# Small decode and memory products cut into pieces between the tiles of the gate units, in a one-layer hybrid decoder step on eight cores

## The chip, the cores and the metric

The kernel runs as one program on the 8 cores of one Trainium2 chip. Cores 0 to 3 are one die, cores 4 to 7 the other. Each core computes its own block of 128 prompt tokens and one decode sequence of 4 tokens; no core waits for another. The metric is the device time of the slowest core, in microseconds (us), lower is better.

## What is computed

One trunk layer: an mLSTM matrix memory and a forgetting attention (FoX) side by side, merged by sigmoid gates, then a SwiGLU feed-forward and a gated input embedding. The change concerns three parts of it. The memory (`q`, `k`, `v` of 4 heads of 128):

```
s = einsum('bhtd,bhsd->bhts', q, k) * w_intra
num = w_inter * einsum('bhtd,bhde->bhte', q, c_st) + einsum('bhts,bhse->bhte', s, v)
den = w_inter * einsum('bhtd,bhd->bht', q, n_st) + sum(s)
h = num / maximum(abs(den), exp(-m_t))
c_new = decay * c_st + einsum('bhs,bhsd,bhse->bhde', w_s, k, v)
```

the decode attention over 4 cached pages of 128 tokens (8 heads of 64, 4 query tokens):

```
lp = einsum('bthd,bshd->bhts', q, kp) * F_SCALE + f_new - f_past
ln = einsum('bthd,bshd->bhts', q, k) * F_SCALE + f_new - f_new
p = softmax(concatenate([lp, ln]))
y = einsum('bhts,bshd->bthd', p[past], vp) + einsum('bhts,bshd->bthd', p[new], v)
```

and the merge:

```
hm = rmsnorm(y_m, g_mh) * sigmoid(m_o)
a = hm @ w_pa
b = y_f @ w_pb
x + (sigmoid(ga) * a + sigmoid(gb) * b) @ w_out
```

## The kernel before, in words

Each core has 132 columns of its own (128 prompt tokens and 4 decode tokens). Its weights come as a stream of 512 KB pieces, and TensorE takes them as **units**. A unit of the later part is 8 tiles (matmuls) of 128x128 float32 weights against 132 columns, written to one of three PSUM banks (`unit_bank`) in turn and copied out by VectorE. In a profile each float32 matmul is two records.

One list, `STEPS` (made by `_steps`, line 157), holds the order of everything: the units in stream order, the loads of pieces, and small steps hung behind a unit by `put`. Every engine walks this same list and does its own share of each step, so the list is each engine's program order.

- `mo` (4 units), `ga` and `gb` (8 each): output and merge gates, 8 tiles a unit, `own_unit` (line 1211, its matmul is L1216).
- `pb` and `pa` (8 each, 4 tiles a unit): the projections of the attention output `yf` and of the memory output `hb`. `pb` comes first: its copy-out writes `merged` (L1030); `pa` writes `part` and adds it to `merged` (L1032, L1034). `pa` waits for `hm_done`, `pb` for `yf_done`.
- `out`, `pj`, then the feed-forward and the embedding gate (`g`, `u`, `dn`, `pg`).

Small steps between the gate units, each a block on TensorE in the order before: `mvalues` behind ga2 (per head 4 products, L1442 to L1445, two of them of 4 columns, then the sums of the denominator, L1447), `msum` behind ga6 (L1453), `mstate` behind gb0 (the new memory, L1461), `slogits` behind gb1 (decode logits, 8 products of 512 columns, L1405 and L1408, and short ones), `sturn` behind gb3 (transposes, L1418), and `svalues` behind gb5 and gb6 (decode values, 20 records each, of 8 columns, L1427 and L1428). VectorE makes what they need: `mden` (a maximum and a reciprocal, L1166 and L1167), `mnum` (`hb`, L1171), `lf` (the copies `lf_tok`, L1131, from the page gather `kvg`, whose indirect DMAs POOL issues at L695) and the new memory itself (`cnew`, L1186). In `lf`'s case the copies stand behind the eight `cnew` instructions of `mstate` in VectorE's order. The weight pieces run up to 11 ahead of their use: slot by slot, SyncE loads a piece when the unit that used the slot last is done.

Of the kernel before, what the change touches and what calls it, by code (L numbers as in the profile page):

```python
# [62 lines left out]
def _stream():  # L63
# [93 lines left out]
def _steps():  # L157

    after = {}

    def put(unit, *steps):
        after.setdefault(UNIT[unit], []).extend(steps)

# [25 lines left out]
    put(("gb", 3), ("sturn", 0))  # L189
    put(("gb", 5), ("svalues", 0))  # L190
    put(("gb", 6), ("svalues", 1))
    put(("gb", 5), ("sig", 1))
    put(("gb", 7), ("sig", 2))
# [47 lines left out]
def program(nc, a, o):  # L241

    ctx = ExitStack()
    with ctx:
# [393 lines left out]
        def _(pool):  # L638
# [36 lines left out]
            for kind, i in STEPS:  # L675
# [34 lines left out]
                elif kind == "mstate":  # L710

                    pool.wait_ge(e_done, 2)
                    pool.wait_ge(ms_mm, 1)
                    own.step(nc.gpsimd.tensor_tensor(kTm[:], mko[:], E[:, :, P - 1:P].to_broadcast([P, HM, DM]), ALU.mult))
                    nc.gpsimd.tensor_tensor(kw_s[:], mk_s[:], E_s[:, :, DS - 1:DS].to_broadcast([DS, HM, DM]), ALU.mult).then_inc(kwf_done, 1)
                    pool.wait_ge(kwf_done, 1)
                elif kind == "unit":
                    what, c = UNITS[i][:2]
                    if what == "out":
                        square(c, c)  # L720
                    elif what == "dn":
                        square(c, KC + c)
                    elif what == "u":
                        out_wait(pool, "u", c)
                        pool.wait_ge(silu_done, c + 1)
                        nc.gpsimd.tensor_tensor(hid[:, c], zg[:, c % 2], zu[:, c % 2], ALU.mult).then_inc(hid_done, 1)  # L726

        @block.scalar
        def _(act):
# [28 lines left out]
            for kind, i in STEPS:  # L758
# [54 lines left out]
                elif kind == "slogits":  # L813
                    act.wait_ge(sl_max, 1)
                    nc.scalar.activation(px[:], LP[0:HF * DS, 0:PAST + DS], ACT.Exp, bias=s_max[:, 1:2], accum_out=s_max[:, 2:3]).then_inc(sl_exp, 1)
# [6 lines left out]
                elif kind == "mvalues":  # L822
# [39 lines left out]
        def _(dve):  # L862
# [103 lines left out]
            def evac(n):  # L966
# [57 lines left out]
                elif what in ("mo", "ga", "gb"):  # L1024
                    if (what, c) == ("mo", 0):
                        unit_wait(dve, "mks", 1)
                    nc.vector.tensor_tensor(z[:, zrow(what, c)], cols, rB[:, PW:], ALU.mult).then_inc(unit_out, 1)
                elif what == "pb":
                    dve.wait_ge(sig_done, 2 + c // (KC // 2))
                    nc.vector.tensor_tensor(merged[:, c], cols, z[:, zrow("gb", c)], ALU.mult).then_inc(unit_out, 1)  # L1030
                elif what == "pa":
                    nc.vector.tensor_tensor(part[:, n % 2], cols, z[:, zrow("ga", c)], ALU.mult).then_inc(unit_out, 1)  # L1032
# [22 lines left out]
            for kind, i in STEPS:  # L1055
# [77 lines left out]
                elif kind == "slogits":  # L1133
                    dve.wait_ge(sl_mm, 1)
                    own.step(nc.vector.tensor_reduce(s_max[:, 0:1], LP[0:HF * DS, 0:PAST + DS], AX.X, ALU.max))
# [17 lines left out]
                elif kind == "sturn":  # L1153
                    dve.wait_ge(st_mm, 1)
                    n = PAGES * HF * DS
                    nc.vector.tensor_copy(pT4[:].rearrange("p j m -> p (j m)"), T0[:, 0:n])
                    nc.vector.tensor_copy(pTn[:], T0[0:DS, n:n + HF * DS]).then_inc(st_done, 1)
                elif kind == "svalues":
                    dve.wait_ge(sv_mm, i + 1)
                    out = (SB, T1)[i][:, 0:WC * 2 * DS].rearrange("p (c j t) -> p c j t", j=2, t=DS)  # L1160
                    for j in range(2):
                        nc.vector.tensor_copy(yf[j * DH:(j + 1) * DH, 2 * i:2 * i + 2, P:], out[j * DH:(j + 1) * DH, 2 * i:2 * i + 2, j, :]).then_inc(yf_done, 1)
# [5 lines left out]
                elif kind == "mnum":  # L1168
                    dve.wait_ge(rden_done, 1)
                    for half in range(2):  # L1170
# [11 lines left out]
                elif kind == "mstate":  # L1182
                    dve.wait_ge(cn_mm, 1)
                    for banks, old, new, last in (((SB, T1), Cx, cnew, P - 1), ((L0, T0), stx, cnew_s, TO - 1)):
                        for h in range(HM):
                            nc.vector.scalar_tensor_tensor(out=new[:, h], in0=old[:, h], scalar=mB[:, h, 1, last:last + 1],  # L1186
                                                           in1=banks[h // 2][:, h % 2 * 256:h % 2 * 256 + DM + 1], op0=ALU.mult, op1=ALU.add).then_inc(cn_done, 1)
# [6 lines left out]
        def _(pe):  # L1194
# [16 lines left out]
            def own_unit(n, tiles, x, ready=None):  # L1211

                for k, (p, first) in enumerate(tiles):
# [5 lines left out]
                ins.then_inc(unit_mm, 1)  # L1219
# [21 lines left out]
            def unit(n):  # L1241
                what, c, r, pieces = UNITS[n]
                bank_wait(pe, n)
# [3 lines left out]
                elif what in ("fq", "mq", "mo", "ga", "gb"):  # L1247
                    if (what, c) == ("mo", 0):
                        pe.wait_ge(xg2_done, 1)
                    own_unit(n, [(pieces[0], k * P) for k in range(KC)], xg if n < START else xg2)  # L1250
# [52 lines left out]
            for kind, i in STEPS:  # L1303
                if kind == "x":
                    arrived(i)
                elif kind == "unit" and i >= PARTS:
# [5 lines left out]
                    elif i > PARTS + 1:  # L1312
                        unit(i)
                elif kind == "rturn":
# [82 lines left out]
                elif kind == "slogits":  # L1397

                    pe.wait_ge(lft_done, 1)
                    pe.wait_ge(later_done, 1)  # L1400
                    pe.wait_ge(qz_done, 1)
                    pe.wait_ge(cn_done, 2 * HM)
                    rows4 = HF * DS
                    for c in range(WC):
                        nc.tensor.matmul(LP[0:rows4, 0:PAST], qz[:, c].rearrange("p h t -> p (h t)"), kvg[:, :, c * PAGE:(c + 1) * PAGE], start=c == 0, stop=False)  # L1405
                    for j in range(PAGES):
                        first = (PAGES - 1 - j) * PAGE
                        nc.tensor.matmul(LP[0:rows4, 0:PAST], lf_tok[:, j].rearrange("p h t -> p (h t)"), later[:, first:first + PAST], start=False, stop=j == PAGES - 1)  # L1408
                    new = LP[0:rows4, PAST:PAST + DS]
                    for c in range(WC):  # L1410
                        nc.tensor.matmul(new, qz[:, c].rearrange("p h t -> p (h t)"), kT[:, c, SEQ:], start=c == 0, stop=False)
                    nc.tensor.matmul(new, sel_h[:].rearrange("p h t -> p (h t)"), nfs[:], start=False, stop=False)
                    nc.tensor.matmul(new, sel_t[:].rearrange("p h t -> p (h t)"), maskq[:], start=False, stop=True).then_inc(sl_mm, 1)
                elif kind == "sturn":
                    pe.wait_ge(sl_p, 1)
                    rows4 = HF * DS
                    for j in range(PAGES):
                        nc.tensor.transpose(T0[:, j * rows4:(j + 1) * rows4], px[:, j * PAGE:(j + 1) * PAGE], ident[0:rows4, 0:rows4])  # L1418
                    nc.tensor.transpose(T0[0:DS, PAGES * rows4:(PAGES + 1) * rows4], px[:, PAST:], ident[0:rows4, 0:rows4]).then_inc(st_mm, 1)
                elif kind == "svalues":  # L1420
# [3 lines left out]
                    for c in range(2 * i, 2 * i + 2):  # L1424
                        out = (SB, T1)[i][:, c * n:(c + 1) * n]
                        for j in range(PAGES):
                            nc.tensor.matmul(out, kvg[:, j, W + c * P:W + (c + 1) * P], pT4[:, j, c * n:(c + 1) * n], start=j == 0, stop=False)  # L1427
                        ins = nc.tensor.matmul(out, tok_s[:, c * P:(c + 1) * P], pTn[:, c * n:(c + 1) * n], start=False, stop=True)  # L1428
                    ins.then_inc(sv_mm, 1)
# [8 lines left out]
                elif kind == "mvalues":  # L1438
                    pe.wait_ge(dn_done, 1)
                    for h in range(HM):  # L1440
                        out = LP[:, h // 2 * 512 + h % 2 * TO:h // 2 * 512 + h % 2 * TO + TO]
                        nc.tensor.matmul(out[:, 0:P], mvo[:, h, 0:DM], sw[:, h], start=True, stop=False)  # L1442
                        nc.tensor.matmul(out[:, 0:P], Cx[:, h, 0:DM], qs[:, h, 0:P], start=False, stop=True)
                        nc.tensor.matmul(out[:, P:], mv_s[:, h, 0:DM], sw_s[:, h], start=True, stop=False)
                        nc.tensor.matmul(out[:, P:], stx[:, h, 0:DM], qs[:, h, P:], start=False, stop=True)  # L1445
# [3 lines left out]
                    ins.then_inc(mv_mm, 1)  # L1449
                elif kind == "msum":  # L1450
# [5 lines left out]
                elif kind == "mstate":  # L1456
                    pe.wait_ge(kwf_done, 1)
                    pe.wait_ge(msum_done, 1)
                    for banks, keys, values in (((SB, T1), kTm, mvo), ((L0, T0), kw_s, mv_s)):
                        for h in range(HM):  # L1460
                            ins = nc.tensor.matmul(banks[h // 2][:, h % 2 * 256:h % 2 * 256 + DM + 1], keys[:, h], values[:, h], start=True, stop=True)  # L1461
# [102 lines left out]
```

## Time and profile before

| | us |
|---|---|
| median of 3 runs | 551.82 (549.82 to 552.13) |
| the profiled execution | 551.71 |
| its span, slowest core (core 2) | 549.9 |
| spans of the 8 cores | 540.6 to 549.9 |
| PE busy in the span | 540.3 (98%) |

The profiled execution's time is 1.8 us above the span of its slowest core. A page's engines are PE (TensorE's matmuls), PEld (its weight loads), DVE (VectorE), ACT (ScalarE), POOL (GpSimd). A view by windows gives for each stretch of a core's span the busy time of each engine and the clock that was granted to TensorE in it, as a share of full speed: 1.00 is 2.4 GHz, 0.50 is 1.2 GHz.

### The profile page before, as it was taken

What the parts mean: (1) busy time and instruction counts of PE and PEld (TensorE: products, weight loads), DVE (VectorE), ACT (ScalarE), POOL (GpSimd) and SP (SyncE); (2) the same over time, 40 slices, a digit from 0 to 9 for tenths busy, and PEclk for the clock granted to TensorE, in tenths of its full rate; (3) what the DMA queues carried; (4) which work ended last, traced back from release to release, by engine and by line L of the source; (5) the groups of instructions that cost most, each with busy time, mean ns of one, the idle gap of its engine ahead of it and who ended that gap; (6) DMA issues with size and microseconds to landing.
All of it is one profiled execution on the core that took longest, in us unless ns stands there. A gap on an engine that the chain in (4) does not pass through costs nothing.

```text
span 549.9 us, 9296 instructions; the slowest of 8 cores (540.6 to 549.9 us)
## 1 busy us (share of the span) xinstructions
PE 540.3 (98%) x3994; PEld 516.2 (94%) x3994; DVE 188.6 (34%) x421; ACT 106.4 (19%) x159; POOL 74.6 (14%) x103
## 2 busy tenths in 40 slices
PE   6999999999999999999999999999999999999997
PEld 6999899999988888898999959999999999999997
DVE  3965336468824243232322522232111111100004
ACT  5823343031021120111110202011200000010011
POOL 4941001010001010000070000003011111101110
PEclk9998999999999999999997998888888888888889
DMA  8973302020242113151179925597777787777821
GB/s 222 316 216 103 111 2 77 1 76 1 81 117 77 39 39 114 39 174 57 41 205 325 339 105 159 159 296 243 245 241 237 249 241 242 249 241 241 251 79 41
DMA packets 26440, 86.48 MB, mean 157 GB/s; under 512 B 4480, under 2 KB 5644, under 8 KB 26400
## 3 DMA queue, kind: packets, MB, share of 16 engines
q1 hardware_dynamic: 25824, 83.78, 48.9%
q0 software_dynamic: 576, 2.11, 1.2%
q8 instruction: 32, 0.52, 0.4%
q14 instruction: 8, 0.07, 0.0%
HBM read 84.23 MB, written 1.65 MB: 156 GB/s over the span
## 4 chain that ended last, share of the span: by engine, by line
PE 96%; DVE 2%; DMA 1%; ACT 0%; issue 0%; SPq 0%; ACTq 0%
PE unit_bank L1216 43%; PE unit_bank L1258 25%; PE unit_bank L1228 6%; PE small_bank L1375 3%; PE unit_bank L1266 2%; PE logit_pair L1354 2%; PE logit_pair L1228 1%; PE turn_pair L1362 1%; PE logit_pair L1344 1%; DMA xraw<-in_xT 1%; PE logit_pair L1355 1%; PE small_bank L1385 1%; PE turn_pair L1216 1%; PE turn_pair L1228 1%; PE logit_pair L1216 1%; PE logit_pair L1405 1%
## 5 line engine op out<-in xcount | busy, mean ns | idle before, releaser
L1216 PE MATMUL unit_bank<-x5g,raw 128*128 128x132 f32 x832 | 112.2, 308 | 0.0
L1216 PEld LDWEIGHTS unit_bank<-x5g,raw 128*128 128x128 f32 x832 | 111.9, 221 | 0.0
L1258 PE MATMUL unit_bank<-wh,xh 128*128 128x256 f32 (+1 forms) x384 | 110.4, 288 | 0.0
L1258 PE MATMUL unit_bank<-wh,xl 128*128 128x256 f32 (+1 forms) x384 | 108.3, 282 | 0.0
L1258 PE MATMUL unit_bank<-wl,xh 128*128 128x256 f32 (+1 forms) x384 | 108.3, 282 | 0.0
L1258 PEld LDWEIGHTS unit_bank<-wh,xh 128*128 128x128 f32 x384 | 72.4, 189 | 0.1
L1258 PEld LDWEIGHTS unit_bank<-wl,xh 128*128 128x128 f32 x384 | 72.3, 188 | 0.0
L1258 PEld LDWEIGHTS unit_bank<-wh,xl 128*128 128x128 f32 x384 | 72.2, 188 | 0.0
L1216 PE MATMUL unit_bank<-hid,raw 128*128 128x132 f32 x352 | 47.8, 309 | 0.0
L1216 PEld LDWEIGHTS unit_bank<-hid,raw 128*128 128x128 f32 x352 | 47.7, 223 | 0.0
L1216 PE MATMUL unit_bank<-xg,raw 128*128 128x132 f32 x320 | 42.9, 297 | 0.1
L1216 PEld LDWEIGHTS unit_bank<-xg,raw 128*128 128x128 f32 x320 | 41.1, 207 | 0.9 <-issue 0.3
L661 POOL TENSOR_TENSOR wl<-raw,wh 128x1024 fp32r<-128x1024 f32 (+1 forms) x6 | 14.5, 2410 | 157.4 <-ACT wh L744 157.4
L1228 PE MATMUL unit_bank<-xh,wh 128*128 128x344 f32 (+1 forms) x72 | 23.6, 329 | 3.4 <-ACT xh L762 3.4
L1037 DVE TENSOR_TENSOR xres<-unit_bank,xres 128x132 f32<-128x132 f32 x16 | 4.7, 295 | 60.0 <-PE unit_bank L1216 60.0
L804 ACT ACTIVATE lg<-lg,nb 128x1024 f32<-128x1024 f32 x8 | 9.2, 1153 | 82.9 <-DVE nb L1114 82.9
L744 ACT CAST wh<-raw 128x1024 fp32r<-128x1024 f32 (+1 forms) x16 | 16.4, 1051 | 42.0 <-PE unit_bank L1266 27.8
L854 ACT ACTIVATE zg<-zg 128x132 f32<-128x132 f32 x22 | 6.9, 313 | 84.9 <-DVE zg L1045 84.9
L1228 PE MATMUL unit_bank<-xh,wl 128*128 128x344 f32 (+1 forms) x72 | 23.1, 322 | 0.0
L726 POOL TENSOR_TENSOR hid<-zg,zu 128x132 f32<-128x132 f32 x22 | 10.2, 465 | 89.2 <-DVE zu L1045 89.2
L1062 DVE TENSOR_TENSOR wl<-raw,wh 128x1024 fp32r<-128x1024 f32 (+1 forms) x10 | 17.4, 1739 | 13.6 <-ACT wh L744 13.6
L1228 PE MATMUL unit_bank<-xl,wh 128*128 128x344 f32 (+1 forms) x72 | 20.8, 326 | 0.0
(307 smaller groups left out, 696.6 us busy)
## 6 DMA issues: line engine op xcount, KB each, us to landing
raw<-in_stream SPq DMA_DIRECT2D x126, 512.0 KB, 4.6
xraw<-in_xT SPq DMA_DIRECT2D x8, 514.0 KB, 11.4
oraw<-in_stream SPq DMA_DIRECT2D x8, 512.0 KB, 8.3
nF<-scratch_fb SPq DMA_DIRECT2D x8, 512.0 KB, 3.8
raw<-in_w_fg SPq DMA_DIRECT2D x2, 544.0 KB, 6.8
mB<-scratch_mrows SPq DMA_DIRECT2D x1, 792.0 KB, 6.2
xg<-in_x_own SPq DMA_DIRECT2D x1, 528.0 KB, 3.3
xres<-in_x_own SPq DMA_DIRECT2D x1, 528.0 KB, 16.2
```

The source lines that it names most:

```text
L661: nc.gpsimd.tensor_tensor(wl[ORDER[p] % NW][:, 0:w], raw[slot(p)][:, 0:w], wh[ORDER[p] % NW][:, 0:w].bitcast(F32), ALU.subtract).then_inc( ...
L726: nc.gpsimd.tensor_tensor(hid[:, c], zg[:, c % 2], zu[:, c % 2], ALU.mult).then_inc(hid_done, 1)
L744: nc.scalar.copy(wh[ORDER[p] % NW][:, 0:w], raw[slot(p)][:, 0:w]).then_inc(w_hi, 1)
L804: nc.scalar.activation(lg[:], lg[:], ACT.Exp, bias=nb[:, i % 2:i % 2 + 1]).then_inc(exp_done, 1)
L854: nc.scalar.activation(zg[:, c % 2], zg[:, c % 2], ACT.Silu).then_inc(silu_done, 1)
L1062: nc.vector.tensor_tensor(wl[ORDER[i] % NW][:, 0:w], raw[slot(i)][:, 0:w], wh[ORDER[i] % NW][:, 0:w].bitcast(F32), ALU.subtract).then_inc( ...
L1216: ins = nc.tensor.matmul(bank(n)[:, 0:TO], whole(p)[:, first:first + P], x[:, k], start=k == 0, stop=k == len(tiles) - 1)
L1228: ins = nc.tensor.matmul(bank(n)[:, 0:hi - lo], s, m[:, k, lo:hi], start=k == 0 and j == 0, stop=k == KC - 1 and j == 2)
L1258: ins = nc.tensor.matmul(bank(n)[:, 0:w], s, m[:, cols], start=k == 0 and j == 0, stop=k == KC - 1 and j == 2)
L1266: ins = nc.tensor.matmul(bank(n)[0:SW, 0:w], x_dec[:, k], m[:, cols], start=k == 0 and j == 0, stop=k == KC - 1 and j == 1)
L1354: nc.tensor.matmul(L0[:], q, kT[rows, i // 2, 0:512], start=True, stop=True)
L1375: ins = nc.tensor.matmul(SB[:, 0:P], V[:, j, i // 2].rearrange("p s d -> p (s d)")[:, first:first + P], pT[:, j * P:(j + 1) * P], start=j ...
```

## The change

It adds steps that stand inside a unit (`put_at(unit, tile, ...)`: after so many of its tiles), cuts the small blocks into pieces, and places them so:

- `mvalues` 0 (the sums of the denominator) behind ga2; the four heads (`mvalues` 1 to 4) one by one in the middle and behind ga3 and ga4. `mden` in the middle of ga4, `mnum` behind it.
- `lf` and the first product of `slogits` in the middle of ga5; the other seven 512-column products one by one in the middle and behind ga5 to gb1, the short ones behind gb1; `msum` in the middle of ga6. The logits are written to `turn_pair` where they were in `logit_pair`, and `sturn` to `logit_pair`.
- `sturn` stays behind gb3; `svalues` becomes 8 pieces of 4 or 6 records behind gb4, then in the middle of and behind gb5, gb6 and gb7, the last behind pa0.
- `pa` runs ahead of `pb` (the two copy-outs change places), and `mstate` becomes 4 pieces behind pa1, pa3, pa5 and pa7. `svalues` ends ahead of it, since both use the same two banks.

The count of matmuls and their shapes stay as they were. The core of the diff:

```diff
-    for kind in ("pb", "pa"):
+    for kind in ("pa", "pb"):
...
+    def put_at(unit, tile, *steps):
+
+        inside.setdefault(UNIT[unit], []).append((tile, steps))
...
-    put(("ga", 3), ("mden", 0))
-    put(("ga", 4), ("mnum", 0))
-    put(("ga", 6), ("msum", 0))
-    put(("gb", 0), ("mstate", 0), ("lf", 0))
-    put(("gb", 1), ("slogits", 0))
-    put(("gb", 2), ("sig", 0))
...
+    put_at(("ga", 3), 4, ("mvalues", 1))
+    put(("ga", 3), ("mvalues", 2))
+    put_at(("ga", 4), 4, ("mvalues", 3), ("mden", 0))
+    put(("ga", 4), ("mvalues", 4), ("mnum", 0))
+    put_at(("ga", 5), 4, ("lf", 0), ("slogits", 0))
...
+    for n in range(4):
+        put(("gb", 4 + n), ("svalues", 2 * n))
+        if n < 3:
+            put_at(("gb", 5 + n), 4, ("svalues", 2 * n + 1))
...
+    put(("pa", 0), ("svalues", 7), ("sig", 2))
+    for n in range(4):
+        put(("pa", 2 * n + 1), ("mstate", n))
...
+        for tile, between in inside.get(n, ()):
+            steps.append(("tiles", (n, tile)))
+            steps += between
...
-            def own_unit(n, tiles, x, ready=None):
+            def own_unit(n, tiles, x, ready=None, upto=None):
 
-                for k, (p, first) in enumerate(tiles):
+                begin, end = done_tiles.get(n, 0), upto or len(tiles)
+                done_tiles[n] = end
+                for k, (p, first) in list(enumerate(tiles))[begin:end]:
...
-                ins.then_inc(unit_mm, 1)
+                if end == len(tiles):
+                    ins.then_inc(unit_mm, 1)
...
+                elif kind == "tiles":
+                    unit(*i)
...
                 elif kind == "mnum":
                     dve.wait_ge(rden_done, 1)
+                    dve.wait_ge(mv_mm, 2)
...
                 elif kind == "sturn":
                     pe.wait_ge(sl_p, 1)
+                    pe.wait_ge(msum_done, 1)
...
                 elif kind == "mstate":
...
+                        pe.wait_ge(yf_done, 4)
```

How TensorE's order moves behind ga2 (`unit_bank` rows are tiles of a gate unit; x8 is a whole unit, x4 half of one). Before, from the last tile row of ga2 to ga3:

```order
L1216 MATMUL unit_bank<-xg_182,raw_97 128x132 x8
L1442 MATMUL logit_pair<-sw,mvo 128x128
L1443 MATMUL logit_pair<-qs,Cx 128x128
L1444 MATMUL logit_pair<-sw_s,mv_s 128x4
L1445 MATMUL logit_pair<-qs,stx 128x4
...
L1447 MATMUL turn_pair<-dn,ones 128x264 x2
L1216 MATMUL unit_bank<-xg_182,raw_98 128x132 x8
L1216 MATMUL unit_bank<-xg_182,raw_99 128x132 x8
```

In the change, the same place:

```order
L1242 MATMUL unit_bank<-xg_182,raw_97 128x132 x8
L1477 MATMUL turn_pair<-dn,ones 128x264 x2
L1242 MATMUL unit_bank<-xg_182,raw_98 128x132 x4
L1483 MATMUL logit_pair<-sw,mvo 128x128
L1484 MATMUL logit_pair<-qs,Cx 128x128
L1485 MATMUL logit_pair<-sw_s,mv_s 128x4
L1486 MATMUL logit_pair<-qs,stx 128x4
L1242 MATMUL unit_bank<-xg_182,raw_98 128x132 x4
```

Four heads in a row have become one head between two half units, and the sums stand ahead of them.

The decode values on TensorE, before, from gb4 (raw_96) and gb5 (raw_97) to gb7 (raw_99):

```order
L1216 MATMUL unit_bank<-xg_182,raw_97 128x132 x8
L1427 MATMUL small_bank<-pT_162,kvg 128x8 x4
L1428 MATMUL small_bank<-pTn,tok_s 128x8
L1427 MATMUL small_bank<-pT_162,kvg 128x8 x4
L1428 MATMUL small_bank<-pTn,tok_s 128x8
L1216 MATMUL unit_bank<-xg_182,raw_98 128x132 x8
```

In the change:

```order
L1242 MATMUL unit_bank<-xg_182,raw_97 128x132 x4
L1461 MATMUL small_bank<-pT_162,kvg 128x8 x2
L1463 MATMUL small_bank<-pTn,tok_s 128x8
L1242 MATMUL unit_bank<-xg_182,raw_97 128x132 x4
L1461 MATMUL small_bank<-pT_162,kvg 128x8 x2
L1242 MATMUL unit_bank<-xg_182,raw_98 128x132 x4
```

Ten products in a row have become two or three between half units.

VectorE ahead of the first decode logits, before (with the semaphores that each instruction waits for):

```order
L1186 SCALAR_TENSOR_TENSOR cnew<-Cx,mB,small_bank 128x129 [waits cn_mm]
L1186 SCALAR_TENSOR_TENSOR cnew<-Cx,mB,small_bank 128x129
L1186 SCALAR_TENSOR_TENSOR cnew<-Cx,mB,turn_pair 128x129 x2
L1186 SCALAR_TENSOR_TENSOR cnew_s<-stx,mB,logit_pair 128x129 x2
L1186 SCALAR_TENSOR_TENSOR cnew_s<-stx,mB,turn_pair 128x129 x2
L1131 COPY lf_tok<-kvg 128x32 [waits pages_in]
```

In the change:

```order
L1187 RECIPROCAL dd<-dd 128x528 [waits dve_own]
L1046 TENSOR_TENSOR z<-unit_bank,rB 128x132 [waits unit_mm]
L1192 TENSOR_TENSOR hb<-logit_pair,dd 128x264 [waits mv_mm,rden_done]
L1192 TENSOR_TENSOR hb<-logit_pair,dd 128x264
L1150 COPY lf_tok<-kvg 128x32 [waits pages_in]
```

The copies that `slogits` waits for stand behind `mnum` now, and no longer behind the new memory.

## Rows read from the trace of the kernel before

**Rows 1.** All cores: span and mean granted clock.

```profile
core 0: 544.9 us, clock 0.922
...
core 2: 549.9 us, clock 0.915
core 3: 541.7 us, clock 0.926
...
core 6: 548.5 us, clock 0.908
core 7: 547.0 us, clock 0.913
```

**Rows 2.** The page, busy time, share of the span and instructions of each engine.

```profile
PE 540.3 (98%) x3994; PEld 516.2 (94%) x3994; DVE 188.6 (34%) x421; ACT 106.4 (19%) x159; POOL 74.6 (14%) x103
```

**Rows 3.** Waits of PE, core 2: in total, times, longest.

```profile
PE logit_pair L1405 <- DVE lf_tok L1131: 0.6, 1, 0.6
PE logit_pair L1453 <- ACT qs L828: 0.6, 1, 0.6
```

**Rows 4.** Windows of core 2: busy by engine, granted clock, DMA share, GB/s.

```profile
275.00:291.00 16.00, 15.94 (x145) 15.33 (x144) 4.17 (x13) 2.30 (x4) 10.54 (x12) 0.99 0.79 219
...
298.00:306.00 8.00, 8.00 (x37) 7.34 (x37) 0.37 (x2) 0.67 (x2) 0.00 (x0) 0.57 0.96 340
...
338.00:351.00 13.00, 13.00 (x83) 12.88 (x83) 1.84 (x8) 0.64 (x1) 0.00 (x0) 0.74 0.38 124
...
356.00:540.00 184.00, 184.00 (x1361) 184.00 (x1360) 27.81 (x95) 20.69 (x49) 23.20 (x52) 0.81 0.74 231
```

**Rows 5.** Timeline of PE, core 2, the two small blocks and the units behind them.

```profile
294.37 0.43 PE L1442 MATMUL logit_pair<-sw,mvo 128*128 128x128 f32 x2
...
295.00 0.42 PE L1444 MATMUL logit_pair<-sw_s,mv_s 4*128 4x4 f32 x2
...
300.47 2.11 PE L1447 MATMUL turn_pair<-dn,ones 128*128 128x264 f32 x4
...
336.23 0.95 PE L1427 MATMUL small_bank<-pT,kvg 128*128 128x8 f32 x8
...
338.73 3.60 PE L1216 MATMUL unit_bank<-xg,raw 128*128 128x132 f32 x16
```

**Rows 6.** Windows of core 6.

```profile
298.00:306.00 8.00, 8.00 (x45) 7.43 (x45) 2.30 (x3) 0.67 (x2) 0.00 (x0) 0.68 0.97 337
...
338.00:351.00 13.00, 13.00 (x70) 12.86 (x70) 1.25 (x6) 0.50 (x1) 0.00 (x0) 0.61 0.24 82
```

**Rows 7.** Windows of core 7.

```profile
306.00:338.00 32.00, 31.68 (x210) 24.17 (x208) 11.30 (x36) 6.44 (x10) 0.00 (x0) 0.91 0.56 196
338.00:351.00 13.00, 13.00 (x83) 12.88 (x84) 1.83 (x8) 0.64 (x1) 0.00 (x0) 0.74 0.40 138
```

**Rows 8.** Windows of core 0.

```profile
306.00:338.00 32.00, 30.90 (x220) 24.63 (x219) 10.19 (x39) 6.43 (x10) 0.00 (x0) 0.98 0.59 215
338.00:351.00 13.00, 13.00 (x98) 12.92 (x98) 2.71 (x11) 0.64 (x1) 0.00 (x0) 0.86 0.53 161
```

**Rows 9.** Window of core 3, instructions that write unit_bank or read it alone.

```profile
298.00:351.00 53.00, 35.19 (x300) 34.39 (x301) 6.85 (x24) 1.00 0.65 212
```

**Rows 10.** Timeline of PE, core 3: a gate unit between two small blocks, then units alone.

```profile
334.41 2.07 PE L1216 MATMUL unit_bank<-xg,raw 128*128 128x132 f32 x16
336.31 0.95 PE L1427 MATMUL turn_pair<-pT,kvg 128*128 128x8 f32 x8
...
340.71 7.36 PE L1216 MATMUL unit_bank<-yf,raw 128*128 128x132 f32 x64
347.91 7.71 PE L1216 MATMUL unit_bank<-hb,raw 128*128 128x132 f32 x64
```

**Rows 11.** The page gather, core 2: its DMA issues on POOL, and their landing.

```profile
L695 POOL DMA_INDIRECT kvg<-in_cache,gather x4: 933/936/1172, 275.8 to 279.8; - x4
...
DMA to landing us min/median/max: 12.0/16.1/18.8
```

More of the change, by code:

```diff
@@ L709, in _ @@
                     pool.wait_ge(em_done, 1)
-                elif kind == "mstate":
+                elif kind == "mstate" and i == 0:
                     pool.wait_ge(e_done, 2)
@@ L1182, in _ @@
                 elif kind == "mstate":
[L1183 to L1187, printed above, removed]
+                    dve.wait_ge(cn_mm, i + 1)
+                    old, new, last = ((Cx, cnew, P - 1), (stx, cnew_s, TO - 1))[i // 2]
+                    for j in range(2):
+                        h = i % 2 * 2 + j
+                        nc.vector.scalar_tensor_tensor(out=new[:, h], in0=old[:, h], scalar=mB[:, h, 1, last:last + 1],
+                                                       in1=(SB, T1, L0, T0)[i][:, j * 256:j * 256 + DM + 1], op0=ALU.mult, op1=ALU.add).then_inc(cn_done, 1)
                 elif kind == "sig" and i == 0:
@@ L1239, in arrived, with unit @@
                     window_part(n, k, (2,))
[L1241 removed]
+            def unit(n, upto=None):
                 what, c, r, pieces = UNITS[n]
[L1243 removed]
+                if n not in done_tiles:
+                    bank_wait(pe, n)
                 if what == "fk":
@@ L1249, in unit @@
                         pe.wait_ge(xg2_done, 1)
-                    own_unit(n, [(pieces[0], k * P) for k in range(KC)], xg if n < START else xg2)
+                    own_unit(n, [(pieces[0], k * P) for k in range(KC)], xg if n < START else xg2, upto=upto)
                 elif what in ("fv", "mk", "mv"):
@@ L1409, in _ @@
[L1409 to L1413, printed above, removed]
+                    old, new = TP[0:rows4, 0:PAST], TP[0:rows4, PAST:PAST + DS]
@@ new lines, in _ @@
+                    if i == 0:
+                        pe.wait_ge(lft_done, 1)
+                        pe.wait_ge(later_done, 1)
+                        pe.wait_ge(qz_done, 1)
+                        pe.wait_ge(den_abs, 2)
+                    if i < WC:
+                        nc.tensor.matmul(old, qz[:, i].rearrange("p h t -> p (h t)"), kvg[:, :, i * PAGE:(i + 1) * PAGE], start=i == 0, stop=False)
+                    elif i < WC + PAGES:
+                        j = i - WC
+                        first = (PAGES - 1 - j) * PAGE
+                        nc.tensor.matmul(old, lf_tok[:, j].rearrange("p h t -> p (h t)"), later[:, first:first + PAST], start=False, stop=j == PAGES - 1)
+                    else:
+                        for c in range(WC):
+                            nc.tensor.matmul(new, qz[:, c].rearrange("p h t -> p (h t)"), kT[:, c, SEQ:], start=c == 0, stop=False)
+                        nc.tensor.matmul(new, sel_h[:].rearrange("p h t -> p (h t)"), nfs[:], start=False, stop=False)
+                        nc.tensor.matmul(new, sel_t[:].rearrange("p h t -> p (h t)"), maskq[:], start=False, stop=True).then_inc(sl_mm, 1)
@@ L1437, in _ @@
                     ins.then_inc(ms_mm, 1)
-                elif kind == "mvalues":
+                elif kind == "mvalues" and i == 0:
                     pe.wait_ge(dn_done, 1)
[L1440 to L1445, printed above, removed]
                     for half in range(2):
@@ L1456, in _ @@
                 elif kind == "mstate":
[L1457 to L1461, printed above, removed]
+                    if i == 0:
+                        pe.wait_ge(kwf_done, 1)
+                        pe.wait_ge(msum_done, 1)
+                        pe.wait_ge(yf_done, 4)
+                    out = (SB, T1, L0, T0)[i]
+                    keys, values = ((kTm, mvo), (kw_s, mv_s))[i // 2]
+                    for j in range(2):
+                        h = i % 2 * 2 + j
+                        ins = nc.tensor.matmul(out[:, j * 256:j * 256 + DM + 1], keys[:, h], values[:, h], start=True, stop=True)
                     ins.then_inc(cn_mm, 1)
```

79 lines of the change are left out of this document (45 added, 34 removed).

## The prediction

> **What bounds the kernel now.** I read the spans of the cores first, since the slowest of the eight is the time; then the page's busy times, TensorE's waits, the granted clock window by window, and TensorE's timeline in the windows whose clock stood out.
>
> No core waits for another, yet the spans differ: core 2 ends at 549.9 us, core 6 at 548.5, core 7 at 547.0, core 0 at 544.9 and core 3 at 541.7; the three not shown end below core 0 [rows 1]. All run the same instructions. TensorE is busy for 98% of core 2's span [rows 2], and in the stretch that is changed it waits twice for 0.6 us [rows 3]. So neither a transfer nor another engine sets the end; what TensorE is given to do, and at which clock, does.
>
> The clock shows the difference. In 298 to 306 us core 2 was granted a mean of 0.57, and 0.74 in 338 to 351 [rows 4]. These are spells at 0.50, that is 1.2 GHz, between stretches at 0.81 or 1.00. The first begins after TensorE has worked since 294.37 on the heads of the memory values, half of whose products have 4 columns; the block ends with the sums at 300.47 [rows 5]. The others begin after a block of decode values, 8 columns each; the gate unit behind the first such block, at 338.73, took 3.60 us busy [rows 5], where core 3's took 2.07 [rows 10]. The same two stretches on core 6 show 0.68 and 0.61 [rows 6]; core 7 shows 0.74 in the second [rows 7], core 0 shows 0.86 [rows 8], and core 3 shows 1.00 from 298 to 351 [rows 9] and ends 8.2 us before core 2. The spans follow the spells.
>
> A second level is 0.81 of full speed: core 2 has it in 356 to 540 us, where units follow each other without small products [rows 4]; core 7's mean of 0.91 in 306 to 338 is made of 0.81 and 1.00 [rows 7].
>
> **The change part by part.**
>
> *Work.* No matmul is added or removed. Per core 16 gate units, 16 half units and the small products stay what they were; they are interleaved differently.
>
> *The 0.50 spells.* A stretch of d us at mean clock c does the work of c times d at full clock. Core 2 lost 8 x (1 - 0.57) = 3.4 us and 13 x (1 - 0.74) = 3.4 us, 6.8 together [rows 4]. Core 6 lost 13 x 0.39 = 5.1 us in the second stretch [rows 6]; in the first it would have been near 0.81 in any case, as core 7's die was, so I count 8 x (0.81 - 0.68) = 1.0. Core 7 lost 13 x 0.26 = 3.4 us [rows 7], core 0 lost 13 x 0.14 = 1.8 [rows 8]. Without the spells the cores end at 549.9 - 6.8 = 543.1 (core 2), 542.4 (core 6), 543.6 (core 7), 543.1 (core 0), and 541.7 (core 3), which had none. The slowest would be core 7 at 543.6: **6.3 us** less than 549.9.
> Will they go? The longest block without a gate tile in it falls from 6.1 us (294.37 to 300.47 [rows 5]) to one head, a quarter of that, 1.5 us; and a block of 20 decode-value records from 2.5 us (336.23 to 338.73 [rows 5]) to 4 or 6 records, 0.5 to 0.75 us. Between any two stand four tiles, 0.9 us. What happens at such a mix is not in the trace of before; the nearest is 275 to 291 us, where whole units alternate with small blocks, and the clock is 0.99 [rows 4]. From above, the bound is that nothing goes (0); from below, that all goes (6.3). I take 6.3, since the nearest row shows no spell.
>
> *Seams.* A gate unit between two small blocks takes 336.31 - 334.41 = 1.90 us, and in a run of units (347.91 - 340.71) / 4 = 1.80 us [rows 10]: 0.10 us for each small stretch that is entered and left. The stretch had 7 blocks that are touched (memory values, `msum`, `mstate`, `slogits`, `sturn`, two of decode values); it has 28 pieces now (5, 1, 4, 9, 1, 8). That is 21 more, at most 2.1 us. It may be 0, where the weight load of a piece's first product hides behind the tile ahead of it, or where a 512-column product hides its neighbour's. I take 1.0.
>
> *Waits on TensorE.* Both 0.6 us waits lose their cause: `msum` comes two half units and more behind `mnum`, and `lf_tok` no longer stands behind eight `cnew` instructions. What is late next: `lf_tok` stands behind `mnum` on VectorE, and `mnum` waits for the last head, while TensorE arrives half a unit (0.9 us) after that head. So the wait for `lf_tok` can stay in part. Between -1.2 us (both go) and 0 (what goes at one place comes back at the other); core 7, which I expect to be last, has little to gain here, so I take 0.
> The page gather is needed earlier than before: the memory block began at 294.4 [rows 5], the sums take 1.2 us at 0.81, and four heads with half a unit each 4 x (1.5 + 0.9), so at about 305 us. Its last DMA was issued at 279.8 and the slowest landed 18.8 us after its issue, so by 298.6 [rows 11]. That leaves 6 us, and costs nothing. Weight pieces are taken at the old rate, 11 slots ahead.
>
> *`pa` ahead of `pb`, and `mstate` behind it.* The same 16 half units; the addition to `merged` is now behind the last `pb`, as it was behind the last `pa`, so `out` begins after the same two VectorE instructions. `mstate`'s inputs are long ready. VectorE's `cnew` pairs and the last copies to `yf` stand between copy-outs that have three banks of slack. On SyncE the stores of the new memory stay at the last `pb`, which is now behind `pa`; the loads behind them wait for that unit anyway. Zero each, hidden behind the units.
>
> *The 0.81 spells.* Before, they fell differently on each core: core 0 had 0.98 in 306 to 338 us and core 7 had 0.91 [rows 7, 8], 2.9 us of lost work on core 7. In the new order the four units behind the memory values no longer stand together; gb2 to gb4 and the half units behind the decode values do. I take no change: between -2.9 us (core 7's spells in 306 to 338 go) and the price of the first rival.
>
> **Sum:** 543.6 + 1.0 = 544.6 us for the slowest core. The profiled execution's time is 1.8 us above its span, and it lies 0.1 us below the median of the runs shown, which I leave out. Forecast **546.4 us**, 5.4 us (1.0%) below 551.82.
>
> **The rivals.**
>
> *The clock is held at 0.81 through the whole stretch.* The blocks of near-idle products may be what let the clock return to 1.00: before 298 us core 2 was at 0.81 and then, on the cores without a 0.50 spell, at 1.00, just after the memory values. Spread out, they may no longer do so. Core 3 spent 35.2 us of gate, `pa` and `pb` instructions at 1.00 in 298 to 351 [rows 9]; at 0.81 they take 35.2 x (1/0.81 - 1) = 8.3 us more. If all 53 us stretched so, it would be 12.4. With 10 us core 3 ends at 541.7 + 10 + 1.0 = 552.7, a time of **554.5 us**, slower than before. It decides from the point where it eats core 3's 8.2 us of lead, less the seams: 7.2 / 0.235 = 31 us of the 53 at 0.81 instead of 1.00. Half of it (5 us) gives 541.7 + 5 + 1 + 1.8 = 549.5. For it: the stretch 356 to 540, which never leaves 0.81 on core 2. Against it: 275 to 291, where units alternate with small blocks at 0.99 [rows 4]. Chance 0.20, of which 0.06 for the full price.
> The Trainium skill, "TensorE: Matmul & The Clock Gate", section "Seeing it yourself", states that with three cores of a die on dense matmuls a current limit takes the whole die to 13/16 of the clock for as long as the load lasts; by that rule this rival would be the forecast, 554.5 us. The trace agrees on the level (0.81) and on 356 to 540, and differs for the mixed stretch, where core 3 has 1.00 from 298 to 351.
>
> *The 0.50 spells stay.* Pieces of 1.5 us with 0.9 us of tiles between them may still bring them, only at other places. If half of core 2's loss stays, 549.9 - 3.4 + 1.0 + 1.8 = 549.3 us; if all does, 552.7. For it: the spells differ from core to core under one program, so chance is in them, and one spell on one of eight cores is enough for 1.7 us. Against it: the mix of 275 to 291 us, without one [rows 4]. Chance 0.15.
>
> *A new wait.* If the page gather or a weight piece landed 8 us later than on core 2, TensorE would stand for what the 6 us do not cover and lose clock besides: 548 to 556 us. DMA share is 0.96 in 298 to 306 [rows 4], so it isn't excluded. Chance 0.05.
>
> **How the numbers follow.** Forecast 0.60, rivals 0.20, 0.15 and 0.05. A measurement of this kernel can tell about 0.5% from no change: below 549.06 us is faster, above 554.58 slower. Faster: the forecast's 0.60, 0.08 of the first rival, 0.06 of the second and 0.01 of the third, 0.75. Slower: the upper end of the first rival and of the third, 0.05. The rest, 0.20, is within. The range: downwards the seams at 0 and core 7's 0.81 spells shorter, where core 0 or 2 (543.1) becomes the last and its waits go, 543.1 - 1.2 + 1.8 = 543.7, and a little less for luck: 543.0. Upwards through half of the first two rivals, to 551.5. The forecast's own range is 543.0 to 548.5, its seams and waits at their bounds.
>
> **What would show each step.** Spells at 0.50 gone on all cores in 290 to 355 us, and the spans within about 3 us of each other: right; any spell at 0.50 there: the second rival. The first tile of `out` comes some 6 us earlier on core 2. The mean clock in 298 to 338 tells the first rival: 0.95 or more is the forecast, below 0.87 is the rival. A wait of over 0.5 us at the first decode logits tells the third. Seams: the busy time of gate units between pieces, and the interval of a half unit with a piece, against 0.90 us plus the piece. If the spans are together and still above 549, the forecast is wrong through 0.81; if they differ as before, through 0.50.

## The result, and the profile after

The changed kernel takes 546.66 us (median of 10 runs, 545.74 to 548.99), the kernel before 552.29 us on the same chip; the ratio is 0.9912, with a 95% interval of 0.9889 to 0.9934. That is 4.9 us or 0.9% less, where 546.4 was forecast. Some executions are in a slower state, with a lower clock on part of the cores; they count in the medians (584.31 and 580.8 us among the ten of the kernel before) and are left out of the ratio, from which the 4.9 us follow. The profiled execution took 546.38 us, 1.8 us more than the span of its slowest core.

The spans of the cores, with the mean granted clock of each over the whole span:

```profile
core 0: 542.2 us, clock 0.930
core 1: 544.6 us, clock 0.925
core 2: 540.7 us, clock 0.932
core 3: 543.8 us, clock 0.928
core 4: 539.6 us, clock 0.933
...
core 6: 542.3 us, clock 0.926
core 7: 541.2 us, clock 0.927
```

Against [rows 1], cores 2, 6 and 7 gained 9.2, 6.2 and 5.8 us, core 0 gained 2.7, and core 3, which had no spell at 0.50 before, lost 2.1. The slowest is now core 1, a core that was not among the last four before.

TensorE's line of the page for core 1, and its only waits in the stretch that was changed:

```profile
PE 537.1 (99%) x3994; PEld 510.9 (94%) x3994; DVE 189.2 (35%) x421; ACT 106.1 (19%) x159; POOL 74.6 (14%) x103
```

```profile
PE turn_pair L1437 <- DVE lf_tok L1150: 0.3, 1, 0.3
```

The two waits of 0.6 us [rows 3], which cores 0 to 3 had, have become one of 0.3, at the first decode logits. Cores 4 to 7 had waited only 0.2 to 0.4 us in all in the stretch, core 7 0.21, and now wait 0.16 (core 5) or not at all. The clock by window, core 2, the same stretches as in [rows 4]:

```profile
core 2: us, PE busy (x) PEld busy (x) DVE busy (x) ACT busy (x) POOL busy (x), PEclk, DMA share, GB/s
298.00:306.00 8.00, 7.73 (x47) 5.44 (x45) 3.89 (x9) 0.64 (x1) 0.00 (x0) 0.96 1.00 329
306.00:338.00 32.00, 32.00 (x231) 25.62 (x232) 6.74 (x23) 5.95 (x10) 0.00 (x0) 1.00 0.54 172
338.00:351.00 13.00, 13.00 (x110) 12.47 (x109) 6.30 (x22) 0.39 (x1) 0.00 (x0) 1.00 0.67 201
356.00:540.00 184.00, 181.19 (x1346) 180.97 (x1344) 27.12 (x93) 22.26 (x54) 23.19 (x52) 0.82 0.72 220
```

and core 7, whose 306 to 338 and 338 to 351 stand in [rows 7]:

```profile
298.00:306.00 8.00, 8.00 (x55) 7.51 (x53) 5.51 (x8) 0.05 (x1) 0.00 (x0) 0.81 1.00 329
306.00:338.00 32.00, 31.93 (x215) 23.44 (x214) 6.83 (x27) 6.28 (x10) 0.00 (x0) 0.99 0.57 191
338.00:351.00 13.00, 13.00 (x110) 12.65 (x109) 4.69 (x17) 0.64 (x1) 0.00 (x0) 1.00 0.64 195
```

The 0.57 and 0.74 of core 2 are gone, and on no core is there a stretch at 0.50 between 290 and 355 us. The 0.81 of full speed still begins at about 291, and ends at 297 to 300 on cores 0 to 3, at 305 to 307 on cores 4 to 7; then every core has 1.00 until 355 to 360. The second spell at 0.81, which was behind core 7's 0.91, did not come back.

One measure shows the rest: the **length of the stretch**, from the first product behind ga2 (`sw,mvo` before, the sums `dn,ones` now) to the first tile of `out`. The work in it is the same on every core and in both kernels. Both ends are starts in TensorE's timeline; of core 3 before and core 2 after:

```profile
293.05 0.44 PE L1442 MATMUL logit_pair<-sw,mvo 128*128 128x128 f32 x2
...
355.45 12.76 PE L1216 MATMUL unit_bank<-merged,raw 128*128 128x132 f32 x93
```

```profile
290.95 1.26 PE L1477 MATMUL turn_pair<-dn,ones 128*128 128x264 f32 x4
...
355.48 12.73 PE L1242 MATMUL unit_bank<-merged,raw 128*128 128x132 f32 x93
```

| length of the stretch, us | core 0 | 1 | 2 | 3 | 4 | 5 | 6 | 7 |
|---|---|---|---|---|---|---|---|---|
| before | 65.5 | 65.7 | 70.3 | 62.4 | 66.2 | 66.6 | 72.5 | 69.5 |
| changed | 64.1 | 64.1 | 64.5 | 64.6 | 64.9 | 65.1 | 64.8 | 65.0 |

Before, the cores differ by 10.1 us, now by 1.0; core 3, which had no spell at 0.50, pays 2.15 us for it. What spread is left in the spans comes from outside. Core 1 stood at 0.50 at 11 to 14 us, near the program's start, which it had not done before; core 2 had such a spell there before and has none now. Core 1 changed, then core 2 before:

```profile
9.00:15.00 6.00, 4.74 (x20) 4.77 (x21) 4.00 (x4) 5.99 (x6) 4.44 (x4) 0.72 0.95 303
```

```profile
9.00:15.00 6.00, 4.98 (x22) 5.01 (x23) 4.29 (x5) 6.00 (x7) 4.60 (x4) 0.72 0.99 320
```

Each is 6 x (1 - 0.72) = 1.7 us of lost work at a place that the change does not touch. Of core 2's 9.2 us the stretch gave 5.8, and core 1, whose span was 544.0 us before, needed 2.2 us more outside the stretch.

### The profile page after: what moved, and what is told of

Read it like the earlier page. It is cut to its first block, busy times and chain, and to the rows that moved or that the text cites. A ratio compares the mean times of both kernels' runs of the same rounds, so it can differ in the third digit from the quotient of the medians.

```text
span 544.6 us, 9298 instructions; the slowest of 8 cores (539.6 to 544.6 us)
## 1 busy us (share of the span) xinstructions
PE 537.1 (99%) x3994; PEld 510.9 (94%) x3994; DVE 189.2 (35%) x421; ACT 106.1 (19%) x159; POOL 74.6 (14%) x103
## 3 DMA queue, kind: packets, MB, share of 16 engines
HBM read 84.23 MB, written 1.65 MB: 158 GB/s over the span
## 4 chain that ended last, share of the span: by engine, by line
PE 97%; DMA 1%; DVE 0%; ACT 0%; SPq 0%; issue 0%; DVEq 0%; ACTq 0%
PE unit_bank L1242 45%; PE unit_bank L1286 25%; PE unit_bank L1255 6%; PE small_bank L1405 3%; PE unit_bank L1294 2%; PE logit_pair L1384 2%; PE logit_pair L1255 1%; DMA xraw<-in_xT 1%; PE turn_pair L1392 1%; PE logit_pair L1374 1%; PE logit_pair L1385 1%; PE small_bank L1415 1%; PE turn_pair L1242 1%; PE turn_pair L1255 1%; PE turn_pair L1437 1%; PE turn_pair L1441 1%
## 5 line engine op out<-in xcount | busy, mean ns | idle before, releaser
L1242 PEld LDWEIGHTS unit_bank<-xg,raw 128*128 128x128 f32 x320 | 39.0, 194 | 7.6 <-issue 4.7
L1064 DVE TENSOR_TENSOR zg<-unit_bank,rB 128x132 f32<-128x132 f32 x22 | 6.5, 295 | 41.4 <-PE unit_bank L1242 41.4
## 6 DMA issues: line engine op xcount, KB each, us to landing
raw<-in_w_fg SPq DMA_DIRECT2D x2, 544.0 KB, 6.5
```

The costliest lines, as they stand in the source:

```text
L1242: ins = nc.tensor.matmul(bank(n)[:, 0:TO], whole(p)[:, first:first + P], x[:, k], start=k == 0, stop=k == len(tiles) - 1)
```

## The experiments

The theory: rows of small products bring the 0.50 spells, and pieces between half units don't. The rivals: the order of the units and copies does it (`pa` first, `mstate` and `lf` moved), or only one of the three cuts does. The edits below are against the changed kernel. The experiments ran on four chips, most likely all others than that of the result: in their profiled executions the clock never stood at 0.81, neither in the stretch nor in 356 to 500 us, and the kernel before takes 520 us there. Expectations that name times near 546 us therefore miss by that alone. The ratio to the kernel before on the same chip is what compares, and so is the length of the stretch, which without 0.81 is the same to 0.02 us, in one kernel, on all cores that have no spell.

**The changed kernel again**, for a measure on these chips.

> The changed kernel itself, on the chip of the three runs beside it. Clock: no spell at 0.50 in 290 to 355 us on any core. The first four experiments ran on a chip whose clock never stood at 0.81 and where the kernel before took 520.25 us; on such a chip I expect 516 to 518 us here, 1 us or more above the kernel with whole decode logits (seams); on a chip with 0.81, 546 to 547 us and a ratio near 0.991.

516.85 us, ratio 0.9956 (0.9923 to 0.9989). The length is 63.12 to 63.13 us on all eight cores, with no spell.

**The kernel before, its trace there.**

> The kernel before itself, for its trace on the chip that it draws. If the chip never stands at 0.81, as in the eight runs so far: spells at 0.50 in 295 to 352 us on at least five of eight cores (behind the memory values on some, behind the decode values on most), 518 to 522 us, and no core near 0.81. If the spells needed the 0.81 level first, there are none behind the memory values.

Spans of 510.7 to 517.4 us, in a profiled execution of 519.14 us. Seven of eight cores have 0.50 behind the decode values, three of them (3, 4, 7) behind the memory values too, though no 0.81 came first. Lengths: 61.40 on core 0, without a spell, 64.73 on core 6, 66.17 to 66.41 on five, and 69.44 on core 3. Core 2 and core 0, over the decode values:

```profile
332.00:348.00 16.00, 16.00 (x96) 15.82 (x96) 1.87 (x9) 0.64 (x1) 0.00 (x0) 0.68 0.36 119
```

```profile
332.00:348.00 16.00, 16.00 (x139) 15.83 (x138) 3.61 (x14) 0.64 (x1) 0.00 (x0) 1.00 0.63 193
```

TensorE is shown busy for all 16 us on both; with 96 records against 139, core 2 got some 30% less done. Busy time does not tell these two apart; the count and the clock do. So the change costs a core without a spell 63.12 - 61.40 = 1.72 us, and saves a disturbed one up to 6.3.

**All three groups whole again**, the new order of units kept.

```diff
-    put(("ga", 2), ("mvalues", 0))
...
+    put(("ga", 2), *[("mvalues", n) for n in (0, 1, 2, 3, 4)])
+    put_at(("ga", 4), 4, ("mden", 0))
...
+    put(("gb", 1), *[("slogits", n) for n in range(9)])
...
+    put(("gb", 5), *[("svalues", n) for n in range(4)])
+    put(("gb", 6), *[("svalues", n) for n in range(4, 8)])
```

> The changed kernel with its three cut groups whole again (memory values behind ga2, decode logits behind gb1, decode values behind gb5 and gb6); pa ahead of pb, mstate behind pa and the earlier lf stay. If the gain is the clock (no spell at 0.50 where the blocks are cut): spells at 0.50 are back on at least 3 of 8 cores in 295 to 350 us, and the time is 549.5 to 552.5 us. If the gain is the order (waits gone, pa first, mstate later): no spell that matters, 545 to 547.5 us.

519.47 us, 0.9981 (0.9955 to 1.0006). Spells behind the decode values are back on five cores (length 63.69 to 65.34, where cores 1, 3 and 5 have 62.02), none behind the memory values. TensorE also waited 1.5 us for `qs`, more than the two waits that the order had taken away. With that wait in it, the new order around whole blocks is worth nothing that can be measured; without it, a core with no spell would need 60.5 us, against 60.2 for the old order without its two waits.

**Decode values whole**, in two blocks of 20 records, all else as changed:

```diff
-    for n in range(4):
-        put(("gb", 4 + n), ("svalues", 2 * n))
-        if n < 3:
-            put_at(("gb", 5 + n), 4, ("svalues", 2 * n + 1))
+    put(("gb", 5), *[("svalues", n) for n in range(4)])
+    put(("gb", 6), *[("svalues", n) for n in range(4, 8)])
...
```

> The changed kernel with the decode values alone as two blocks of 20 records behind gb5 and gb6. Clock: spells at 0.50 behind one or both blocks on several cores, none in 295 to 306 us; each costs a core about 1.7 us, so 548 to 550.5 us. Order: 546.7 us, as the changed kernel, less about 0.3 for the seams saved.

520.09 us, 1.0011 (0.9982 to 1.0041). The length is 63.12 on cores 3 and 7, 64.79 on four and 66.46 on two; core 0 and core 3:

```profile
328.00:344.00 16.00, 16.00 (x109) 15.84 (x108) 2.38 (x10) 0.64 (x1) 0.00 (x0) 0.79 0.45 159
```

```profile
328.00:344.00 16.00, 16.00 (x139) 15.83 (x138) 4.24 (x17) 0.64 (x1) 0.00 (x0) 1.00 0.57 184
```

This one cut, undone, takes the whole gain away and nothing else changes: 63.12 on the cores without a spell is the changed kernel's own length.

**Memory values whole**, with `mden` in the middle of ga4 and `mnum` behind it:

```diff
+    put(("ga", 2), *[("mvalues", n) for n in (0, 1, 2, 3, 4)])
+    put_at(("ga", 4), 4, ("mden", 0))
+    put(("ga", 4), ("mnum", 0))
```

> The changed kernel with the memory values alone as one block behind ga2. Clock: spells at 0.50 in 297 to 305 us on one or two cores (two of eight had one before), none later in the stretch; 546.7 to 549 us, the slowest core being hit only sometimes. Order: 546 to 547 us and no spell.

521.91 us, 1.0044 (1.0011 to 1.0076), with spells on all eight cores (lengths 67.3 to 68.6). It is no clean test: `mden` now stood right ahead of `mnum` and `lf` on VectorE, and TensorE waited 2.4 to 3.0 us; on core 3

```profile
308.58 1.04 PE L1435 MATMUL turn_pair<-kvg,qz 128*32 128x512 f32 x2 [2.96 <-DVE lf_tok L1148]
```

and its spell, 310 to 313 us, follows that wait and not the block. On cores 0, 1 and 4, though, the spell begins at 296 to 300 us, at the block and some 9 us ahead of the wait; on the other five it begins within 1.2 us of the wait's end.

**Memory values whole, without that wait** (`mden` half a unit after the block, logits whole, decode values cut):

```diff
+    put(("ga", 2), *[("mvalues", n) for n in (0, 1, 2, 3, 4)])
+    put_at(("ga", 3), 4, ("mden", 0))
...
+    put(("gb", 1), *[("slogits", n) for n in range(9)])
```

> Of the three groups only the decode values are cut: memory values and decode logits stand as blocks, and the denominator's reciprocal is moved up by one unit so that nothing waits for it. Clock: no spell at 0.50 behind gb5 and gb6; on a chip without 0.81 none behind the memory values either (the run with all blocks had none there), so within 0.5 us of the kernel with whole logits; on a chip with 0.81, spells in 297 to 305 us on one or two of eight cores, 0 to 2 us more. Order: the same time as all others beside it, within the seams.

513.43 us, 0.9883 (0.9818 to 0.9948). There are spells at the memory values on four cores, which I had not expected, each with its price (length 60.26 without, 61.93 on three, 63.50 on one), and none at the decode values. Yet the time is that of the next kernel, which has no spell. In the profiled execution the last core, 6 with 510.9 us, was none of the struck ones. So cutting the memory values takes their spells away, and is worth nothing that shows here.

**Logits whole** behind gb1, memory and decode values cut, run on three chips:

```diff
-    put_at(("ga", 5), 4, ("lf", 0), ("slogits", 0))
-    put(("ga", 5), ("slogits", 1))
+    put_at(("ga", 5), 4, ("lf", 0))
...
+    put(("gb", 1), *[("slogits", n) for n in range(9)])
```

> The changed kernel with the decode logits alone as one block behind gb1. These products have 512 columns, so no spell at 0.50 by the clock theory. Seams: 8 fewer at 0.10 us as I had put them gives 545.9 us; by the changed kernel's own trace a piece of logits with its half unit takes 2.07 us against 0.90 + 0.86, 0.3 us each, so 544.3 us. If whole units standing together bring back a spell at 0.81 in 306 to 322 us (up to 2.7 us), 546 to 547.5 us.

> The kernel with whole decode logits once more, beside the changed kernel. Seams: 2.0 to 2.6 us faster than it, on either kind of chip, with no spell at 0.50 in 290 to 355 us. If it is no faster, its 1.05% over the kernel before came from the clock alone and the seams are worth nothing. On a chip with 0.81, whole units ga5 to gb1 side by side may bring a spell at 0.81 and take back up to 2.7 us.

> The best kernel so far (memory values and decode values cut, logits whole) once more: 0.988 of the kernel before on a chip without 0.81. On a chip with 0.81: 543.5 to 546 us, if the seams saved (2 to 2.8 us) are not taken back by a spell at 0.81 in 306 to 322 us; 546 to 548 us if they are.

514.70, 514.09 and 514.15 us, ratios 0.9895 (0.9856 to 0.9934), 0.9881 (0.9822 to 0.9940) and 0.9894 (0.9853 to 0.9935). No spell on any core in 290 to 355, no wait, and a length of 60.26 or 60.27 on all 24. The logits are no cause of spells as a block, and cutting them costs 63.12 - 60.26 = 2.86 us. On core 3 of the second run the eight products take 0.86 us each:

```profile
312.10 3.62 PE L1430 MATMUL turn_pair<-kvg,qz 128*32 128x512 f32 x8
315.56 3.60 PE L1434 MATMUL turn_pair<-later_than,lf_tok 128*32 128x512 f32 x8
318.99 0.39 PE L1437 MATMUL turn_pair<-kT,qz 128*32 128x4 f32 x8
```

**Logits in four pieces of two products**, between whole units:

```diff
+    put(("ga", 5), ("slogits", 0), ("slogits", 1))
+    put(("ga", 7), ("slogits", 2), ("slogits", 3))
+    put(("gb", 0), ("slogits", 4), ("slogits", 5))
+    put(("gb", 1), *[("slogits", n) for n in (6, 7, 8)])
```

> The changed kernel with the decode logits in four pieces of two 512-column products, each behind a whole unit. If each logits seam costs what the changed kernel's trace says (0.3 us), four fewer seams save 1.2 to 1.4 us: on a chip without 0.81 a ratio near 0.992 to the kernel before, between the changed kernel's 0.9956 and 0.989 with whole logits. If the cost of cut logits is not in the seams but in their place among half units, the ratio is near one of the two ends. No spell at 0.50 in 290 to 355 us.

513.81 us, 0.9914 (0.9872 to 0.9957); the times can't be told from the block's. The length can: 61.20 to 61.22 on all cores, 0.95 us for three pieces more.

**Memory values cut, decode values and logits whole.**

```diff
+    put(("gb", 1), *[("slogits", n) for n in range(9)])
...
+    put(("gb", 5), *[("svalues", n) for n in range(4)])
+    put(("gb", 6), *[("svalues", n) for n in range(4, 8)])
```

> Of the three groups only the memory values are cut. Clock: spells at 0.50 behind gb5 and gb6 on most cores, each 1.7 us, so 3 to 5 us above the kernel with whole logits and cut decode values. Order: within 0.5 us of that kernel.

516.54 us, 0.9950 (0.9915 to 0.9986), 2.45 us above the logits block on the same chip, a little under what was expected. Six cores have a spell behind the decode values (61.91 to 65.04); the two without have 60.26.

**The same with the decode values in one row of 40 records** behind gb6.

```diff
+    put(("gb", 6), *[("svalues", n) for n in range(8)])
```

> Of the kernel with whole logits and cut memory values, the decode values in one row of 40 records (about 5 us) behind gb6. Clock: every core falls to 0.50 there, where blocks of 20 records left one or more cores out; the spell lasts as long as before or longer, 515 to 518 us. If the spells had come from something else that falls in those places (a wait, the DMA load), cores without one remain.

516.03 us, 0.9933 (0.9909 to 0.9958), not slower than the two blocks. But the spell is now on all eight cores (lengths 61.86 to 65.04), for 10 us on core 7:

```profile
326.00:344.00 18.00, 18.00 (x114) 17.82 (x113) 2.74 (x12) 0.64 (x1) 0.00 (x0) 0.72 0.39 133
```

In this one execution the longer row spared no core, and the longest stretch is as long as with two blocks.

## Why the prediction was right, and which steps missed

**The 0.50 spells: right.** They went on every core. Six executions with memory and decode values cut, that of the result and five of the experiments, show none on any core in 290 to 355 us. Core 2 was given 6.8 us of lost work, less seams of 1.0, and its stretch is 5.8 us shorter; that the two agree to the tenth is luck, as the seams were dearer and the 0.81 cheaper than was put (below). That the blocks are their cause is shown for the decode values by three kernels that differ from a kernel without spells in nothing but whole decode values, and get the spells back there. For the memory values the whole block brings spells on four cores with no wait beside it, while the same block with everything whole brought none: chance is in it. On these chips their cut moved no time. One reading was off without harm: core 2's first spell began at 298.2 us, inside the block, so that the 6.1 us of its heads hold 2.2 us at 0.50; on core 3 the heads take 5.3 us.

**Seams: mis-sized.** The term was 1.0 us between 0 and 2.1. At full clock a core without a spell pays 1.72 us net, and its waits fell from 1.2 to 0.27 us, so the seams cost 1.72 + 0.93 = **2.65 us**, above the upper bound. They are not spread over 21 pieces. Without cut logits the length is 60.26, against 61.40 - 1.2 = 60.2 for the order before without its waits: the cuts of memory and decode values cost 0.06 us together. The kernels with only one of the two cut have the same 60.26 on their cores without a spell, so neither cut costs anything that shows. The logits cost 2.86 - 0.27 = 2.59 us for 8 more pieces, 0.32 each; three more cost 0.95, again 0.32. The 0.10 was read off small blocks between units [rows 10], with no 512-column product among them. On core 1 of the changed kernel:

```profile
305.43 1.04 PE L1437 MATMUL turn_pair<-kvg,qz 128*32 128x512 f32 x2 [0.27 <-DVE lf_tok L1150]
306.40 1.17 PE L1242 MATMUL unit_bank<-xg,raw 128*128 128x132 f32 x8
307.50 1.04 PE L1437 MATMUL turn_pair<-kvg,qz 128*32 128x512 f32 x2
...
332.55 1.17 PE L1242 MATMUL unit_bank<-xg,raw 128*128 128x132 f32 x8
333.56 0.51 PE L1461 MATMUL small_bank<-pT,kvg 128*128 128x8 f32 x4
333.92 1.15 PE L1242 MATMUL unit_bank<-xg,raw 128*128 128x132 f32 x8
334.90 0.51 PE L1461 MATMUL small_bank<-pT,kvg 128*128 128x8 f32 x4
335.34 0.38 PE L1463 MATMUL small_bank<-pTn,tok_s 4*128 4x8 f32 x2
335.65 1.17 PE L1242 MATMUL unit_bank<-xg,raw 128*128 128x132 f32 x8
```

A logits piece and a half unit take 307.50 - 305.43 = 2.07 us, where 0.86 and 0.90 would be 1.76. Two half units and ten records of decode values take 335.65 - 332.55 = 3.10, where a unit of 1.80 and half a block, 1.25 [rows 5, 10], would be 3.05. The weight loads tell where the 0.3 us go:

```profile
306.40 0.97 PEld L1242 LDWEIGHTS unit_bank<-xg,raw 128*128 128x128 f32 x8 [0.84 <-issue]
307.50 0.14 PEld L1437 LDWEIGHTS turn_pair<-kvg,qz 128*32 128x32 f32 x2
308.48 0.97 PEld L1242 LDWEIGHTS unit_bank<-xg,raw 128*128 128x128 f32 x8 [0.84 <-DVE z L1046]
```

The next tile's load begins at 308.48, as the long product ends, and lies beside no product. It is no wait for the copy-out `z` that the row names: the load at 306.40, in the middle of a unit, comes 0.84 us late as well and waited for nothing that the profile shows. That the whole 0.32 us is this load is argued from the rows, not shown by a run.

**Waits: within the bounds.** 0 was taken between -1.2 and 0, for core 7. There they fell by 0.21. On a core with both waits they fell by 0.93, and 0.3 us stayed at `lf_tok`, the place that was named; that makes up for more than half of the seams' error of 1.65 on such a core, and for little of it on core 7.

**The 0.81 spells: mis-sized, beyond the bound.** "No change" was taken, with -2.9 us as a bound on core 7. Its stretch became 4.5 us shorter where spells less seams gave 2.4, and core 6's 7.7 where they gave 5.1. Core 7's time at 0.81 within the stretch, before, and then the whole stretch in the changed kernel:

```profile
294.84:306.50 11.66, 11.66 (x76) 10.82 (x75) 2.97 (x4) 0.67 (x2) 0.00 (x0) 0.81 1.00 334
314.50:329.50 15.00, 14.79 (x69) 7.83 (x68) 3.83 (x16) 0.08 (x1) 0.00 (x0) 0.81 0.35 111
357.00:364.32 7.32, 7.32 (x56) 7.32 (x55) 4.08 (x14) 0.00 (x0) 0.00 (x0) 0.81 1.00 288
```

```profile
294.08:307.00 12.92, 12.85 (x80) 11.25 (x78) 6.07 (x11) 1.32 (x3) 0.00 (x0) 0.81 0.99 337
307.25:359.05 51.80, 51.80 (x389) 43.74 (x389) 16.31 (x56) 6.33 (x10) 0.00 (x0) 1.00 0.59 191
```

At 0.19 us of lost work per us, that is 6.5 us before and 2.5 now: the spell in the middle went, as the bound had it, and the one ahead of `out` too. With the 3.4 us of the 0.50 spells, 7.4 us were won for 4.5 less, so seams less waits took some 2.9 us on core 7, where 1.0 stood in the sum. Why 0.81 no longer comes there is not shown; no experiment had it.

The sum, 544.6 us for the slowest span, was met to the tenth by luck. Core 7, whose sum it was, ended at 541.2, 3.4 us below it: 2.1 us from the two terms above and 1.3 from outside the stretch. Core 1 ended at 544.6 with 1.7 us lost near its start.

**The order, the gather, `pa`, `mstate`:** no wait on a page, and no new one at `pa` or `mstate`. Beyond the waits that are counted above, the order shows in nothing: 60.26 us against 60.2. Zero was right.

**The slowest core** was to be core 7, with spans within some 3 us; it was core 1, and they differ by 5.0. The stretch did draw together, to 1.0 us. The step took what each core does outside the stretch for unchanged, and it was not.

**The rivals.** The clock was not held at 0.81: 1.00 from 298 to 307 us on, through all the pieces. The Trainium skill, "TensorE: Matmul & The Clock Gate", section "Seeing it yourself", states that a current limit takes a whole die to 13/16 of the clock and holds it there while the load lasts. The dense units from 356 us on agree in the profile of the result (0.82 on core 2); the mixed stretch does not, and in the experiments' profiles the same units on all eight cores ran at 1.00 from 356 to 500 us. What the rival would have cost stays untried. The 0.50 spells did not stay, and the new wait did not come.

**Open:** whether the kernel with whole logits keeps its 2.8 us where the clock falls to 0.81, and what each of the three cuts is worth there; no experiment's profile shows 0.81.

## What to carry to other kernels

Where cores with equal work end apart, compare the granted clock in equal windows before looking for waits, and time one stretch of equal work on every core: here it gave a cut's cost to 0.1 us where the total moves by several for other reasons. Cut the rows of near-empty products (8 columns or fewer) that lie ahead of a spell, and put them between tiles, where they cost next to nothing; leave long products together, since each piece of them that is set between tiles cost 0.32 us here. Price a cut by the shape of the product that is cut, not by the number of pieces.

## What was not expected of the hardware

- One program, the kernel before, took 551.71 us in one profile and 519.14 in another: 0.81 in 356 to 540 us [rows 4] against 1.00 in 356 to 500.
- With 0.81 and 0.50 out of the way, the stretch of one kernel is the same on eight cores and three chips to 0.01 us (60.26 or 60.27).
- TensorE was shown busy throughout the rows that brought 0.50 (16.00 of 16 us on core 0 with the decode values whole), so a pause in the profile is not needed. A wait of 3 us had a spell behind it too.
- Products of 8 columns cost almost nothing between tiles, products of 512 columns on 32-column weights 0.32 us each.
